# A decoder block on eight cores: transposes placed elsewhere in the mixer's output and at the end of each half

### Which function is being tuned?

```python
x = layer_norm(ALPHA * x + 0.5 * swiglu(x, ffn1_w_in, ffn1_w_out), ln1_g, ln1_b)   # LayerNorm 0
mix = token_mixer(x, ...)          # gated short convolution and S5 state space, then merged @ mix_w_out
x = layer_norm(ALPHA * x + mix, ln2_g, ln2_b)                                       # LayerNorm 1
x = layer_norm(ALPHA * x + 0.5 * swiglu(x, ffn2_w_in, ffn2_w_out), ln3_g, ln3_b)   # LayerNorm 2
e = (p @ ple_w_in) * jax.nn.sigmoid(x @ ple_w_gate)
x = layer_norm(ALPHA * x + e, ln4_g, ln4_b)                                         # LayerNorm 3
```

### Which lines change?

In the mixer's output the transposes of tiles 0 to 2 come behind the output tiles 3 to 5, that of tile 3 directly behind that of tile 2, and those of tiles 4 to 7 behind one of the first four FFN units each. The casts go two tiles ahead of the transposes. The normalized value of LayerNorm 1 goes into two buffers of its own (before, the even tiles used the space of the FFN's scratch `TMPA`), and the unused result of its square goes to `JUNK` instead of the cast's buffers. At the end of each half, the transposes of tile 7 stand between the gate and the embedding of tile 5; gate 6 follows, then (in the first half) the unit of the next half, then embedding 6, gate 7 and embedding 7.

```diff
         for s in range(8):
             out.append(("mo", m, s))
-            if s > 1:
-                out.append(("t", m, 2, s - 2))
+            if 3 <= s < 6:
+                out.append(("t", m, 2, s - 3))
+            if s == 5:
+                out.append(("t", m, 2, 3))
         for i in range(len(UNITS)):
             unit(m, 1, i)
-            if i in (0, 2):
-                out.append(("t", m, 2, 6 + i // 2))
-        embed_at = {3: (0,), 4: (1,), 5: (2, 3), 6: (4,), 7: (5, 6)}
+            if i < 4:
+                out.append(("t", m, 2, 4 + i))
+        embed_at = {3: (0,), 4: (1,), 5: (2, 3), 6: (4,)}
         for s in range(8):
             out.append(("o", m, 1, s))
             if s > 0:
                 out.append(("t", m, 3, s - 1))
             for e in embed_at.get(s, ()):
                 out += [("pg", m, e), ("pe", m, e)]
+        out += [("pg", m, 5), ("t", m, 3, 7), ("pe", m, 5), ("pg", m, 6)]
         if m == 0:
             out += [("f", 1, 0) + u for u in UNITS[:AHEAD]]
-        out += [("t", m, 3, 7), ("pg", m, 7), ("pe", m, 7)]
+        out += [("pe", m, 6), ("pg", m, 7), ("pe", m, 7)]
     return out
...
-    T_LN = [[T0, T0], [T0, view(R1o + 16 * KB, F32, [1024])], [T0, T0]]
+    JUNK = view(ZZ1o, BF16, [1024])
+    T_LN = [[T0, T0], [view(R1o + o * KB, F32, [1024]) for o in (16, 20)], [T0, T0]]
...
-            if s >= 2 and l < 3:
+            if s >= 2 and l in (0, 2):
                 full(act, ("t", m, l + 1, s - 2))
-            x, unused = X[:, s, :], XB[s % 2]
+            x, unused = X[:, s, :], JUNK if l == 1 else XB[s % 2]
...
                 evac_t(m, ln, s)
-                if s < 7 and ln != 2 or s < 5:
-                    cast(m, ln - 1, s + 1)
-                elif s == 5:
-                    cast(m, 1, 6)
-                    cast(m, 1, 7)
+                ahead = 2 if ln == 2 else 1
+                if s + ahead < 8 and (ln, s) != (2, 3):
+                    cast(m, ln - 1, s + ahead)
             elif kind == "mo":
                 m, s = key[1:]
                 square(m, 1, s, key)
-                if s == 1:
-                    cast(m, 1, 0)
+                if s in (1, 2, 6):
+                    cast(m, 1, s - 1)
```

### What did one profiled run look like?

One profiled execution on the slowest core, in us unless ns is written; L12 is line 12 of the kernel. 1 busy time (PEld: TensorE's weight loads), 2 busy tenths in 40 slices (PEclk: granted clock), 3 DMA queues, 4 the chain that ended last, 5 costly groups with the idle time before them and its releaser, 6 DMA issues.

```text
span 1535.2 us, 19872 instructions; the slowest of 8 cores (1528.7 to 1535.2 us)
## 1 busy us (share of the span) xinstructions
PE 1427.9 (93%) x6996; PEld 663.0 (43%) x7136; DVE 716.6 (47%) x1180; ACT 422.8 (28%) x608; POOL 127.2 (8%) x168
## 2 busy tenths in 40 slices
PE   3998999999997999999979999999999889999993
PEld 1444444444443444444434444444444344444441
DVE  0688444378367311135651222436845741113476
ACT  2112323431324311123331111233232341111332
POOL 1000000000002000011210000000000110001111
PEclk9999999999899999999989999999989999999997
DMA  9696850334733398470459992012383309664111
GB/s 149 95 143 129 144 138 1 75 50 69 113 79 55 70 150 133 73 96 28 93 102 169 196 182 55 1 56 49 62 138 83 55 28 166 117 115 54 43 42 55
DMA packets 45040, 140.27 MB, mean 91 GB/s; under 512 B 19216, under 2 KB 27408, under 8 KB 34192
## 3 DMA queue, kind: packets, MB, share of 16 engines
q0 software_dynamic: 25376, 106.96, 43.3%
q1 hardware_dynamic: 19568, 32.03, 6.7%
HBM read 235.45 MB, written 10.49 MB: 160 GB/s over the span
## 4 chain that ended last, share of the span: by engine, by line
PE 81%; DVE 10%; issue 3%; DMA 3%; ACT 2%; POOL 1%; DVEq 0%; ACTq 0%; POOLq 0%
PE psall L537 36%; PE psall L550 17%; PE psall L597 4%; PE psall L679 4%; DVE arena L968 2%; PE psall L649 2%; DVE arena L991 2%; PE psall L704 2%; DMA arena<-ffn_w_in 2%; PE psall L647 2%; PE psall L684 2%; PE psall L633 2%; PE psall L585 2%; PE psall L692 2%; PE psall L715 2%
## 5 line engine op out<-in xcount | busy, mean ns | idle before, releaser
L537 PE MATMUL psall<-arena 128*128 128x512 bf16 x2758 | 612.8, 381 | 37.9 <-DMA arena<-ffn_w_in 26.7
L537 PEld LDWEIGHTS psall<-arena 128*128 128x128 bf16 x2816 | 275.8, 98 | 369.3 <-issue 44.1
L1172 DVE TENSOR_TENSOR arena<-arena,psall 128x512 bf16<-128x512 f32 x176 | 121.0, 688 | 417.7 <-ACT arena L819 401.4
L550 PE MATMUL psall<-arena 128*128 128x512 bf16 x1378 | 305.2, 379 | 2.0 <-ACT arena L897 0.4
L819 ACT ACTIVATE arena<-psall 128x512 f32<-128x512 f32 x176 | 105.0, 597 | 475.5 <-PE psall L537 433.0
L550 PEld LDWEIGHTS psall<-arena 128*128 128x128 bf16 x1408 | 137.0, 98 | 163.2 <-issue 1.3
L773 ACT ACTIVATE arena<-arena 128x1024 bf16<-128x1024 f32 (+1 forms) x64 | 67.6, 1057 | 232.2 <-DVE arena L968 225.5
L968 DVE SCALAR_TENSOR_TENSOR arena<-arena,psall 128x1024 f32<-128x1024 f32 x48 | 58.6, 1220 | 126.6 <-PE psall L550 116.1
L945 DVE TENSOR_TENSOR arena<-arena 128x16 f32<-128x16 f32 (+8 forms) x188 | 98.7, 525 | 20.7 <-ACT arena L814 2.8
L434 POOL TENSOR_TENSOR arena<-arena 128x1 f32<-128x1 f32 x64 | 69.4, 1085 | 407.2 <-DVE arena L982 407.2
L1003 DVE SCALAR_TENSOR_TENSOR arena<-arena 128x1024 f32<-128x1024 f32 x64 | 82.0, 1284 | 25.8 <-POOL arena L434 24.4
(11 more groups left out here) (121 smaller groups left out, 975.3 us busy)
## 6 DMA issues: line engine op xcount, KB each, us to landing
arena<-ffn_w_in POOLq DMA_DIRECT2D x44, 1024.0 KB, 13.1
arena<-ffn_w_out POOLq DMA_DIRECT2D x8, 1536.0 KB, 20.4
arena<-ffn_w_out POOLq DMA_DIRECT2D x8, 1280.0 KB, 19.2
arena<-x SPq DMA_DIRECT2D x16, 512.0 KB, 18.7
arena<-mix_w_g_ssm POOLq DMA_DIRECT2D x8, 1024.0 KB, 10.2
out<-arena SPq DMA_DIRECT2D x16, 512.0 KB, 2.7
arena<-mix_w_g_conv POOLq DMA_DIRECT2D x8, 768.0 KB, 7.5
arena<-x_t POOLq DMA_DIRECT2D x4, 1024.0 KB, 12.9
```

The source lines that it names most:

```text
L537: ins = pe.matmul(bank(key, h), lhsT=w[:, k, c0:c0 + 128], rhs=XT[:, k, th * 512:(th + 1) * 512], start=k == 0, stop=k == 7)
L550: ins = pe.matmul(bank(key, h), lhsT=H[:, k, s * 128:(s + 1) * 128], rhs=WOUT[:, k, h * 512:(h + 1) * 512], start=k == 0, stop=k == NF - 1)
L1172: free(dve.tensor_tensor(H[:, f, th * 512:(th + 1) * 512], TMPA[u % 2], bank(key, 1), ALU.mult), key)
```

### How fast was the old version?

| | |
|---|---|
| time, median of 3 runs | 1534.44 us (1532.04 to 1537.09) |
| the profiled execution's own time | 1536.32 us |
| its span on the slowest core | 1535.2 us |
| TensorE (PE) busy | 1427.9 us, 93% |
| VectorE (DVE) busy | 716.6 us, 47% |
| ScalarE (ACT) busy | 422.8 us, 28% |
| GpSimd (POOL) busy | 127.2 us, 8% |
| chain of work that ended last | PE 81%, DVE 10%, issue 3%, DMA 3%, ACT 2%, POOL 1% |

### What did the forecast say?

The prediction took TensorE to bound the kernel, idle ahead of late transposes and gates. It summed 9 + 3.8 + 4.5 = 17 us off 1534.4 to 1518 us, range 1511 to 1527.

### Did it help?

The kernel needs nearly the same time, 0.16% less.

| | before | after |
|---|---|---|
| time, median of 20 runs each | 1534.42 us | 1531.88 us |
| ratio after to before, 95% interval | | 0.9984 [0.9977, 0.9991] |
| span of the profiled execution, slowest core | 1535.2 us | 1530.2 us |
| spans of the 8 cores | 1528.7 to 1535.2 us | 1520.7 to 1530.2 us |

The change won 2.5 us (0.0016 × 1534.4; 1.4 to 3.5 by the interval), where 17 were forecast.

What follows compares the result with a forecast made beforehand.

Steps and rivals of the forecast that it cites:

- the mixer's output: Mixer output of both halves: with later transposes VectorE runs without holes, saving 4.5 us a half, 9 us in all.
- the last end: End of a half: TensorE restarts with gate 6 and reaches gate 7 with its operand ready, saving 3.8 us at the end.
- the end of the first half: First half's end: the gate also releases the next activations' load, which moves 4.5 us earlier.
- the forecast end near 502: Mixer output on VectorE: eight tiles at 4.77 us without holes end near 502 instead of 506.6.
- The forecast's other new wait: Mixer output, TensorE: the fifth FFN unit waits 1.4 us for the eviction of tile 7, now directly before it.
- The wait ahead of the transposes of tile 7: End of a half: TensorE idles 6.5 us ahead of transpose 7, instead of 9.84 us ahead of the gate.

### Why was the prediction wrong?

The direction was right and the size was not: 17 us were forecast (9 in the mixer's output, 3.8 at the last end, 4.5 at the end of the first half), 2.5 measured. The main cause is at the end of the first half, which was to win 4.5 us and lost 4.1: with that end alone put back into its old order, the kernel took 0.9957 of the time before instead of 0.9984. The load of the next half's activations went out 4 us behind the gate that releases it, because a reciprocal root that the new order delays stands ahead of its issue on GpSimd.

**The gate came sooner, the load that it releases did not.** The prediction said that gate 7, the gate of the half's last tile, would end 4.5 us earlier, and with it the load of the next half's activations, which waits for this gate. The first clause held: 4.4 us, counted from the half's last FFN output tile. The second was the step that failed. Three lists had to be read together, those of TensorE, VectorE and GpSimd: GpSimd issues this load in program order behind the reciprocal root of tile 6. Before, this root ran at 777.3 us, long ahead of the end of gate 7 (785.7). In the changed order the embedding of tile 6 stands behind an FFN unit of the next half, VectorE takes it only after that unit's product, the root runs at 780.05, and the load goes out at 781.47, 4 us behind the end of gate 7. So the load won 1.0 us, not 4.5. The Trainium skill says of DMAs that "any semaphore wait happens on the issuing sequencer before dispatch" (DMA: Bandwidth & Descriptors, section Anatomy of one DMA — SWDGE (gpsimd) path). The trace agrees: before, GpSimd stood idle for 7.53 us at the issue, until gate 7 had ended. The trace after shows that the instructions ahead of the issue hold it in the same way: no idle time lies between the root and the issue.

**The saved time turned into a wait behind it.** With TensorE ahead of the load, every core waited 3.9 to 8.3 us for it, where before none waited over 1.5. On the slowest core the load also took 15.3 us from issue to landing, for 12.0 before. Behind the wait the granted clock of TensorE was 0.89 over 18 us there. With the load's issue alone moved ahead of the root, four cores no longer waited, four waited 2.5 to 3.0 us, the clock behind the wait was 1.00, and the kernel took 0.9935 of the time before: 10 us won, and 7.5 us over the change as it was. That shows the issue order as the main cause. It also suggests that the rest of this term was sound: with its load issued in time, the new end of the first half was 3.4 us faster than the old one (0.9935 for 0.9957 of the time before, two intervals that overlap), where 4.5 were forecast. Why the load's own duration differs from core to core (11.1 to 15.6 us, from its issue to the unit that waits for it) stays open.

**The mixer's output was worth 3.4 us, not 9.** The prediction let VectorE run its eight tiles without holes. It had counted a wait of 4 us ahead of the transposes of tile 3 on TensorE, and 1.5 us for a slowed clock behind it, but not that output tile 6 stands behind this wait. Tile 6's products came late and slowly, and VectorE stood idle for 2.88 us ahead of it: the eight tiles took 41.6 us for 43.3 before (from the first sum to the last normalized tile, 461.96 to 503.53 and 463.36 to 506.63), not the 38.6 that the forecast end near 502 stood for. With the mixer's part of the change alone the kernel took 0.9978 of the time before. With tile 6's products put in front of the transposes of tile 3, VectorE had no hole left and took the 38.6 us. TensorE's stretch from the first output product to the fifth FFN unit, 57.9 us before and 55.5 with the change, then fell to 53.5: 4.4 us less than before, where the prediction had counted 4.5 a half. So the missing piece of this term is the place of output tile 6. In the time of the whole kernel that edit gave 2.9 us over the change, an amount at the edge of the noise. The forecast's other new wait, 1.4 us of the fifth FFN unit for the eviction of tile 7, came at 1.47.

**The last end was nearly right.** Forecast were 3.8 us; the trace shows 2.7, and the kernel with that end and the mixer part was 3.2 us faster than with the mixer part alone, a difference that is not clear of the noise by itself. The wait ahead of the transposes of tile 7 was forecast at 6.5 us and came at 6.47. What was missed is that the embedding of tile 5 stands behind this wait too and runs slowly there (4 products in 1.91 us, 1.03 elsewhere).

The three parts, 3.4 + 3.2 − 4.1 us, make up the 2.5 by construction, since each is a difference between two of the timed kernels; the sum is no further evidence. Of the 14.8 us that the forecast was too high (17.3 less 2.5), 8.6 lie at the first half's end, 5.6 in the mixer's output and 0.6 at the last end.

### What carries over to other kernels?

When one engine's order changes, follow every transfer that its work releases to the instruction in front of that transfer's issue: an issue queue that also computes passes a delay of the computing on to the load. Ask of every wait that a new order moves, not only how long it is, but what stands behind it on the same engine. And where an end runs into a transfer, as the first half's does here, time won ahead of the transfer's issue counts, time won behind it doesn't.

### What did the runs show of the hardware?

The length of a wait alone did not tell whether TensorE lost its clock behind it. Each row is the stretch behind one wait (stretch us, length, busy us of PE, PEld, DVE, ACT, POOL with counts, PEclk, DMA share, GB/s). PEclk is the granted clock, the third number from the end: 1.00 is 2.4 GHz, 0.50 is 1.2 GHz, and a value between them is a mean over both. First two waits in the kernel before, then one with tile 3's transposes moved, then one core of the changed kernel.

```profile
473.87:478.89 5.02, 5.02 (x18) 2.06 (x18) 2.37 (x3) 3.10 (x4) 1.49 (x1) 0.67 0.33 70
485.54:489.60 4.06, 4.01 (x23) 1.92 (x24) 2.89 (x4) 2.68 (x4) 1.49 (x1) 1.00 0.00 0
```

```profile
494.12:499.30 5.18, 5.18 (x19) 2.08 (x20) 4.68 (x8) 2.21 (x3) 1.94 (x2) 0.69 0.01 3
```

```profile
790.00:808.00 18.00, 18.00 (x84) 8.21 (x85) 2.75 (x4) 2.81 (x5) 1.10 (x2) 1.00 1.01 191
```

In the kernel before, 2.99 us of idling were followed by 15 products in 5.02 us at 0.67. The same wait, 2.98 to 3.02 us, slowed the products on seven of the eight cores, and not on the eighth, where 2.98 us were followed by 15 products in 3.40 us at 1.00. Back on the first core, 2.75 us (ahead of the transposes at 485.54) were followed by 15 products in 3.62 us at 1.00. With tile 3's transposes moved, 2.76 us were followed by 16 products in 5.18 us at 0.69. In the changed kernel the wait for the load was followed by 0.89 to 0.92 over 18 us on seven cores, but by 1.00 on the core that waited least, 3.86 us. TensorE had run products right up to each of these waits; what else decided is open.
